# Attention scores of the prompt in two rounded parts, with the keys' parts in the place of the branches' buffers

### What does this kernel compute?

```python
def mem_kv(mem, g, w_k, w_v):
    m = rmsnorm(mem, g)
    k = (m @ w_k).reshape(Bn, N_MEM, N_XHEADS, XHEAD_DIM)   # 256 memory tokens, 4 heads of 256
    v = (m @ w_v).reshape(Bn, N_MEM, N_XHEADS, XHEAD_DIM)
    return k, v

def cross_attend(h, k, v, w_q, w_o):
    q = (h @ w_q).reshape(Bn, L, N_XHEADS, XHEAD_DIM)
    s = jnp.einsum('blhd,bmhd->bhlm', q, k).astype(jnp.float32) * (XHEAD_DIM ** -0.5)
    p = jax.nn.softmax(s, axis=-1).astype(v.dtype)
    o = jnp.einsum('bhlm,bmhd->blhd', p, v).reshape(Bn, L, D_MODEL)
    return o @ w_o

# one layer (x is 1,024 wide):
m = mixer_block(rmsnorm(x, g_mix), ...)     # 4 branches of 512, projected, gated, summed, then w_mix_out
x = x + m
x = x + cross_attend(rmsnorm(x, g_x), mem_k, mem_v, w_xq, w_xo)
x = x + sq_relu_mlp(rmsnorm(x, g_ffn), w_ff1, w_ff2)
```

### What does the change do?

Eight buffers of the branches are placed side by side just under `mem_pair`, and `keys_pair` (two float32r parts of the keys) lies over them; `q_hi` and `q_lo` lie over `gated` and `merged`. ScalarE copies the keys into their rounded part in two halves, behind `panel_hi` of v0 and v1. VectorE subtracts for the rest, a half behind projection unit 15 and a half behind unit 19. ScalarE rounds each query into `q_hi`; VectorE subtracts for `q_lo`, behind `values_out(0)` and `panel_lo` of v2 and v3, and it is this subtraction that gives the bank back. Each score product becomes three: hi x hi, hi x lo, lo x hi.

```diff
--- before.py
+++ after.py
@@ -234,21 +234,30 @@
     gates = wide[:, :].rearrange("p (i t) -> p i t", t=T)
     probs = wide[:, 2048:3072].rearrange("p (h m) -> p h m", h=HEADS)
     probs_t = wide[:, 3072:4096].rearrange("p (i t) -> p i t", t=P)
-    a_ext, b_ext, d_ext = sb("a_ext", [P, CT, EXT_A]), sb("b_ext", [P, CT, EXT_B]), sb("d_ext", [P, CT, EXT_D])
-    sig = sb("sig", [P, 2, TX])
+    stage_cols = (CT * EXT_A, CT * EXT_B, CT * EXT_D, 2 * TX, CT * T, 2 * (TX - B_COL), CT * T, CT * LEN_D)
+    stage_bytes = [-(-4 * n // 32) * 32 for n in stage_cols]
+    stage_at = place["mem_pair"] - sum(stage_bytes)
+
+    def staged(i, n):
+
+        return nc.alloc_sbuf_tensor_at(f"staged{i}", [P, n, stage_cols[i] // n], F32,
+                                       offset=stage_at + sum(stage_bytes[:i]))
+
+    a_ext, b_ext, d_ext, sig = staged(0, CT), staged(1, CT), staged(2, CT), staged(3, 2)
+    pooled, bh, bb, conv = staged(4, CT), staged(5, 2), staged(6, CT), staged(7, CT)
+
+    keys_pair = nc.alloc_sbuf_tensor_at("keys_pair", [P, 2, KT, N_MEM], F32R, offset=stage_at)
+    q_hi = nc.alloc_sbuf_tensor_at("q_hi", [P, KT, TOK], F32R, offset=place["gated"])
+    q_lo = nc.alloc_sbuf_tensor_at("q_lo", [P, KT, TOK], F32R, offset=place["merged"])
     win = sb("win", [P, 2, EXT_A])
-    pooled = sb("pooled", [P, CT, T])
-    bh, bb = sb("bh", [P, 2, TX - B_COL]), sb("bb", [P, CT, T])
     b_tmp = sb("b_tmp", [P, 3, LEN_B])
     states = b_tmp[:, :, :].rearrange("p i t -> p (i t)")[:, 0:STATES]
     keys_own = win[:, :, :].rearrange("p i t -> p (i t)")[:, 0:KT * OWN_MEM].rearrange("p (k t) -> p k t", k=KT)
-    conv = sb("conv", [P, CT, LEN_D])
     dn = sb("dn", [P, CT, T])
     cv, cu = sb("cv", [P, CT, T]), sb("cu", [P, CT, T])
     ln_sq = sb("ln_sq", [P, CT, T])
     v_tok, vs_tok = sb("v_tok", [P, CT, P]), sb("vs_tok", [CT * DEC_L, P])
     v_short = sb("v_short", [P, CT * DEC_L])
-    q = gated[:, :, :, :].rearrange("p s b t -> p (s b) t")
     q_s = sb("q_s", [P, KT, 32])
     soft = sb("soft", [P, 4, HEADS + 1])
     probs_s = sb("probs_s", [P, N_MEM])
@@ -301,6 +310,7 @@
         "conv_ready", "d_sum", "d_xc", "d_sqd", "d_var", "d_std", "dn_ready", "d_out"))
     merged_ready = sem("merged_ready")
     x1_sq, x1_sum, x1_std, h2_ready = sem("x1_sq"), sem("x1_sum"), sem("x1_std"), sem("h2_ready")
+    k_hi, k_lo, q_rounded = sem("k_hi"), sem("k_lo"), sem("q_rounded")
     scored, max_ready, exp_ready, p_ready, p_turned, pt_ready = (sem(n) for n in (
         "scored", "max_ready", "exp_ready", "p_ready", "p_turned", "pt_ready"))
     ss_max, ss_exp, ss_ready = sem("ss_max"), sem("ss_exp"), sem("ss_ready")
@@ -648,12 +658,16 @@
 
             pe.wait_ge(x1_std, 1)
             pe.wait_ge(d_std, 1)
+            pe.wait_ge(k_lo, 2)
             for hd in range(HEADS):
                 for j in range(2):
                     pe.wait_ge(*is_out(("q", 2 * hd + j)))
                 out = PS[:, BANKS + hd // 2, (hd % 2) * N_MEM:(hd % 2 + 1) * N_MEM]
                 for j in range(2):
-                    ins = mm(out, q[:, 2 * hd + j, 0:TOK], keys[:, 2 * hd + j, :], start=j == 0, stop=j == 1)
+                    k = 2 * hd + j
+                    mm(out, q_hi[:, k, :], keys_pair[:, 0, k, :], start=j == 0, stop=False)
+                    mm(out, q_hi[:, k, :], keys_pair[:, 1, k, :], start=False, stop=False)
+                    ins = mm(out, q_lo[:, k, :], keys_pair[:, 0, k, :], start=False, stop=j == 1)
             ins.then_inc(scored, 1)
             free(("ss", 0))
             pe.wait_ge(kc_in, 16)
@@ -870,6 +884,11 @@
 
             for m in range(V_EARLY):
                 panel_hi("v", m)
+            act.wait_ge(states_packed, 1)
+            act.wait_ge(*is_out(("k", KT - 1)))
+            for j in range(2):
+                part = slice(j * half, (j + 1) * half)
+                f(keys_pair[:, 0, part, :], keys[:, part, :], ACT.Copy).then_inc(k_hi, 1)
             f(soft[:, 0, 0:1], eps[:, :], ACT.Sqrt)
             for m in range(KT):
                 square(("mix", m), x1, m, x1_sq)
@@ -879,7 +898,7 @@
             for m in range(KT):
                 act.wait_ge(*is_done(("q", m)))
                 f(q_s[:, m, 0:DEC_L], bank(("q", m))[:, TOK:T], ACT.Copy)
-                f(q[:, m, :], bank(("q", m))[:, 0:T], ACT.Copy).then_inc(out_sem(("q", m)), 1)
+                f(q_hi[:, m, :], bank(("q", m))[:, 0:TOK], ACT.Copy).then_inc(q_rounded, 1)
                 if m in (4, 5):
                     panel_hi("v", m - 2)
             panel_hi("v", 4)
@@ -1128,6 +1147,11 @@
                     dve.wait_ge(merged_ready, m - 1)
                 v.tensor_tensor(gated[:, m % 2, b, :], bank(("p", i))[:, 0:T], gates[:, b * KT + m, :],
                                 ALU.mult).then_inc(out_sem(("p", i)), 1)
+                if (m, b) in ((3, 3), (4, 3)):
+                    part = slice((m - 3) * half, (m - 2) * half)
+                    dve.wait_ge(k_hi, m - 2)
+                    v.tensor_tensor(keys_pair[:, 1, part, :], keys[:, part, :], keys_pair[:, 0, part, :].bitcast(F32),
+                                    ALU.subtract).then_inc(k_lo, 1)
                 if (m, b) in ((KT - 2, BRANCHES - 1), (KT - 1, 1)):
                     panel_lo("v", m - (KT - 2))
 
@@ -1159,6 +1183,11 @@
             for m in range(V_EARLY, V_EARLY + 2):
                 panel_lo("v", m)
 
+
+            for m in range(KT):
+                dve.wait_ge(q_rounded, m + 1)
+                v.tensor_tensor(q_lo[:, m, :], bank(("q", m))[:, 0:TOK], q_hi[:, m, :].bitcast(F32),
+                                ALU.subtract).then_inc(out_sem(("q", m)), 1)
 
             dve.wait_ge(scored, 1)
             scores = PS[:, BANKS:BANKS + 2, :].rearrange("p b (h m) -> p (b h) m", h=2)
```

### Where does the old version spend its time?

The page is one execution under the profiler, slowest core; times in us unless marked ns, Lnnn a source line. Parts: engine busy times, 40 slices in busy tenths (PEclk is TensorE's granted clock), DMA queues, the critical chain, the costliest instruction groups (busy, mean ns, idle before and its releaser), DMA issues.

```text
span 392.9 us, 8590 instructions; the slowest of 8 cores (392.2 to 392.9 us)
## 1 busy us (share of the span) xinstructions
PE 383.2 (98%) x3107; PEld 373.9 (95%) x3107; DVE 152.8 (39%) x367; ACT 90.2 (23%) x211; POOL 62.6 (16%) x131
## 2 busy tenths in 40 slices
PE   6999999999999999999999999999999999999994
PEld 6999999999999988999999978999999999999993
DVE  1452998619926376334423265133111110000102
ACT  2131103343354472002111461211111112000002
POOL 0004784012000000133320000022222220000000
PEclk9999999999999999999999999999999999999998
DMA  7999999999998499699997999089999999950001
GB/s 192 336 326 333 342 339 334 330 333 347 339 340 290 128 282 334 216 269 282 304 311 228 270 309 319 4 237 284 317 344 334 344 339 341 340 191 2 0 2 57
DMA packets 16311, 103.80 MB, mean 264 GB/s; under 512 B 2032, under 2 KB 2544, under 8 KB 4368
## 3 DMA queue, kind: packets, MB, share of 16 engines
q1 hardware_dynamic: 15840, 103.00, 81.0%
q10 hardware_dynamic: 432, 0.27, 0.2%
HBM read 102.23 MB, written 1.03 MB: 263 GB/s over the span
## 4 chain that ended last, share of the span: by engine, by line
PE 95%; DMA 2%; SPq 1%; issue 0%; ACT 0%; DVE 0%; POOLq 0%; DVEq 0%; ACTq 0%
PE ps L463 55%; PE ps L745 15%; PE ps L618 8%; PE ps L594 4%; PE ps L578 4%; DMA ring<-first 2%; PE ps L579 2%; PE ps L595 2%; PE ps L490 1%; PE ps L630 1%; PE ps L706 1%; PE ps L656 1%; PE ps L468 1%; SPq L401 0%; PE ps L733 0%
## 5 line engine op out<-in xcount | busy, mean ns | idle before, releaser
L463 PE MATMUL ps<-h,ring 128*128 128x136 f32 (+2 forms) x640 | 76.8, 280 | 0.0
L463 PEld LDWEIGHTS ps<-h,ring 128*128 128x128 f32 x640 | 75.8, 189 | 0.1
L463 PE MATMUL ps<-h,extra 128*128 128x136 f32 (+1 forms) x384 | 45.6, 278 | 0.0
L463 PEld LDWEIGHTS ps<-h,extra 128*128 128x128 f32 x384 | 45.1, 189 | 0.0
L1017 DVE SCALAR_TENSOR_TENSOR conv<-d_ext,cols_s,conv 128x166 f32<-128x166 f32 x120 | 43.6, 438 | 0.0
L745 PE MATMUL ps<-big,ring 128*128 128x136 f32 x320 | 37.7, 279 | 0.0
L745 PEld LDWEIGHTS ps<-big,ring 128*128 128x128 f32 x320 | 37.4, 190 | 0.0
L463 PE MATMUL ps<-x_in,extra 128*128 128x136 f32 x256 | 30.1, 278 | 0.0
L463 PE MATMUL ps<-x_in,ring 128*128 128x136 f32 x256 | 30.0, 278 | 0.0
L463 PEld LDWEIGHTS ps<-x_in,extra 128*128 128x128 f32 x256 | 29.9, 189 | 0.0
L618 PE MATMUL ps<-branch,ring 128*128 128x136 f32 x256 | 29.8, 279 | 0.0
(11 more groups left out here) (204 smaller groups left out, 444.1 us busy)
## 6 DMA issues: line engine op xcount, KB each, us to landing
ring<-weights SPq DMA_DIRECT2D x64, 1024.0 KB, 12.5
extra<-weights SPq DMA_DIRECT2D x26, 1024.0 KB, 18.3
ring<-first SPq DMA_DIRECT2D x3, 512.0 KB, 9.3
big<-mem SPq DMA_DIRECT2D x1, 1024.0 KB, 23.7
k_cache_s<-k_cache SPq DMA_DIRECT2D x1, 1024.0 KB, 9.5
v_cache_s<-v_cache SPq DMA_DIRECT2D x1, 1024.0 KB, 11.9
x_in<-x SPq DMA_DIRECT2D x2, 332.0 KB, 5.5
mats_s<-mats SPq DMA_DIRECT2D x1, 608.0 KB, 24.1
```

Source lines behind the costliest of these rows:

```text
L463: ins = mm(bank((n, i))[:, 0:width], w[:, k, :], rhs(k), start=k == 0, stop=k == KT - 1)
```

### What were the times without the change?

| what | before |
|---|---|
| time, median of 3 | 394.37 us (394.08 to 394.69) |
| profiled execution | 394.48 us, its span 392.9 us |
| TensorE busy | 383.2 us (98%) |
| VectorE / ScalarE / GpSimd busy | 39% / 23% / 16% |
| DMA | 103.80 MB, mean 264 GB/s |
| share of the chain of waits | TensorE 95%, DMA 2% |
| score products (L656) on the chain | 0.9% |
| VectorE, 128x136 from PSUM (L1136) | 301 ns each |

### What happened to the run time?

The kernel now needs 2.4% more time.

The changed kernel takes 404.0 us against 394.5: ratio 1.0243, 95% interval 1.0226 to 1.0260. Forecast were 398.4 us and a range of 396.9 to 400.4.

A forecast was written before the change was run, and what follows sets the result against it. TensorE, busy for 98% of the span, was taken to bound the kernel, so gaps add to the end: +1.7 (projections) + 2.9 (queries) - 0.6 (scores) = +4.0 us, giving 398.4 us, range 396.9 to 400.4.

The forecast's parts named there:

- what a stop costs: TensorE's stops: counted at their own length, +1.7 and +2.9 us; possible loss of granted clock only widened the range upward.
- The first stop: Branch projections, before unit 22: TensorE waits about 1.7 us for bank 16, free at about 180.9 instead of 179.2.
- The second stop: Queries, before query 6: it could start at 220.2 but gets query 0's bank at about 223.15, a 2.9 us wait.
- The scores: Score products: 24 single-record products in the rounded type take about 2.83 us instead of 3.45, 0.6 us less.
- the case that only the shorter products remain: Whole kernel: value weights land early enough, VectorE's order costs no bank wait, 393.8 us; chance of faster 0.04.
- The direction and its reason: Whole kernel: slower, chance 0.93, through bank waits of 1.7 us in the projections and 2.9 us in the queries.

### Why was the prediction wrong?

- **Main cause.** The change made TensorE stop twice for a PSUM bank that VectorE gave back late, once in the branch projections and once in the queries, and on the slowest core the array ran for some us behind each stop at the lower of its two clock levels. There the stops are 2.9 and 3.05 us, the work behind them takes 3.2 and 1.75 us longer, and the shorter scores give 0.6 back: +10.2 us of the +10.3 measured on that core. With only the order of two pieces of work changed, and all of the new work kept, the time is 0.9983 of the kernel before (0.9967 to 0.9999). So nothing else in the change costs time that these runs can tell; the interval is 0.6 us wide to each side.
- **The step that failed: what a stop costs.** The prediction added up the stops at their own length and left their effect on the clock out of the sum, as something that might push upward, with 2.0 us of its range for it. Measured, the work behind the two stops takes 4.9 us longer, of 10.9 us of loss on the slowest core, with the granted clock at 0.51 behind the first stop and 1.00 ahead of it; 4.5 us of this are the clock, and the rest is 0.23 us for each new start, which a core at full clock pays too. The kernel of before with a single stop of 3.1 us put in, and nothing else, took 1.0149 times its time: 5.9 us for 3.1 us of stop. The Trainium skill bears on this, in "TensorE: Matmul & The Clock Gate", section "What's actually happening": the array's clock is gated by how busy TensorE has recently been, and it is either half or full. The traces agree: 1.00 before the stops, 0.50 to 0.51 behind them where it fell. The same page, section "HAM oscillation — how this bites in real kernels", tells of a kernel in which every burst of matmuls starts cold behind its wait for a transfer. Here the last 32 products of the queries start so on six of eight cores, at 6.98 us for 3.94 us of work on one of them, and on two cores they run at full clock.
- **The first stop was mis-sized.** It stands before the 23rd projection (unit 22), whose bank is given back only when VectorE has waited for the keys' copies, which ScalarE makes behind the first two value panels. It was computed as 1.7 us from one core, core 5, where these panels could be copied from 176.23 us. The time is that of the slowest core, and this term hangs on a landing that differs by core: 174.75 to 177.28 us in the profiled run, with stops of 0.8 to 3.0 us, 2.9 on the slowest core. The kernel before had the spread already, 175.32 to 177.22 us. On core 5 itself the stop was 2.1 us: the bank came free at 180.8 us, computed as 180.9, but TensorE got there 0.5 us earlier than in the kernel before. A term that a transfer releases should be taken from the latest core.
- **The second stop was right.** It stands before query 6, whose bank is that of query 0. That bank is given back only after VectorE has made the rest of value panel 3, which waits for ScalarE's copy behind query 5. Forecast were 2.9 us, measured 3.06 on all eight cores. With the query differences made between the value panels it is gone.
- **The scores were right.** Instead of eight float32 products there are 24 in the rounded type; at 0.12 us each they were forecast at 2.83 us and took 2.82, against 3.45 before. With both stops gone the time is 393.9 us, where 393.8 was put down for the case that only the shorter products remain.
- **The direction and its reason were right**: slower, through a bank wait in the projections and one in the queries. The size was less than half of the measured one, +4.0 us for +9.5.

### What carries over to other kernels?

When work is added to an engine that also gives buffers back, follow each bank from its last reader to its next writer in the order of that engine's program, and put the release ahead of anything that waits for another engine or a transfer; here moving two pieces of work turned +2.4% into -0.2%. Price a stop of a TensorE that otherwise runs without a break at about twice its length on the slowest core (5.9 us of time for a stop of 3.1 us here), and take every term that a transfer releases from the latest core.

### What was not expected of the hardware?

- Stops of the same length cost differently. Behind the same stop of 3.06 us in the queries, the 32 matmul records that take 3.94 us at full clock took 3.94, 5.4 to 5.6 or 6.98 us on different cores of one run of the changed kernel. With eight cores and the slowest one counting, one core on which the clock falls is enough: behind a stop of 3.06 to 3.11 us it fell on six of the eight cores in each of the three profiles that have one there (the changed kernel, the one with the keys' copies moved ahead, and the kernel before with one wait put in).
- Shorter stops are no sure protection. In the changed kernel stops of 2.04 and 2.12 us in the projections (before unit 22) were followed by low clock (11.17 us for 80 records), while one of 1.81 us there, and those of 2.14 to 2.78 us on four cores in the profile of the kernel with only the query differences moved, were not (9.5 us). What decides between them isn't settled by these runs.
